# A gated two-branch encoder block on one core: a drain and the gates' combinations are placed behind the product pairs, a wait asks for five drains, and spills and refetches go in halves

### What is the reference?

```python
h = rmsnorm(x, norm_gain[l])                                   # 256 x 4096
proj = jnp.einsum('bsd,dn->bsn', h, w_in[l])
qa, ka, va, za, qb, fb, ib, zb, ga, gb = jnp.split(proj, SPLIT_POINTS, axis=-1)
a = window_sink_attention(qa, ka, va, attn_sinks[l]) * jax.nn.silu(za)     # 256 x 2048
ob = hgrn2_chunkwise(qb, fb, ib, lower_bounds[l])
...
b = ob.astype(x.dtype) * jax.nn.silu(zb)                                   # 256 x 2048
y = (jax.nn.sigmoid(ga) * jnp.einsum('bsc,cd->bsd', a, w_up_attn[l])
     + jax.nn.sigmoid(gb) * jnp.einsum('bsc,cd->bsd', b, w_up_hgrn[l]))
x = x + jnp.einsum('bsd,de->bse', y, w_out[l])
return rmsnorm(x, final_norm_gain)
```

### What was edited?

Five edits. (1) In blocks 1 to 3 and 5 to 7, `drain 5` of the block before moves from ahead of the first quad's sums to behind its four subtractions; in block 4, whose first five tiles are plain, to behind the fourth tile of that stretch (tile 4). `drain 4` moves ahead of the subtraction of the tile it followed. (2) PE's first quad waits for five drains and no longer six. (3) `mix_step` is called after a quad and no longer after a plain tile, with other places in its tables. (4) `save` becomes two DMAs of 512 KB, after tiles 6 and 11 in place of one of 1 MB after tile 8; each waits for six drains as before. (5) The two DMAs of a `fetch` go out after tiles 9 and 19 and no longer both after tile 12.

```diff
+EMPTIED = 5
...
-MIX_X = {(5, 3): 0, (5, 8): 1, (5, 13): 2, (6, 3): 3}
...
+MIX_X = {(4, 1): [0], (4, 2): [1], (5, 0): [2], (5, 1): [3]}
+MIX_SUM = {(5, 2): [0], (6, 0): [1], (6, 1): [2], (6, 2): [3]}
...
+SAVE_AT = [6, 11]
+FETCH_AT = [9, 19]
...
-            def save(b):
+            def save(b, t):
 
                 sp.wait_ge(drained, DRAINS * (b + 1))
-                sp.dma_start(saved[b], cols_u[:, :, :, :].rearrange("p t two n -> p (t two n)")).then_inc(spilled[b], 16)
-
-            def fetch(g):
+                sp.dma_start(saved[b][:, t * 2 * BLK:(t + 1) * 2 * BLK], cols_u[:, t, :, :].rearrange("p two n -> p (two n)")
+                             ).then_inc(spilled[b], 16)
+
+            def fetch(g, i):
...
-                if 0 < b <= UPS and k == SAVE_AT:
-                    save(b - 1)
-                if G0 <= b < O0 and k == FETCH_AT:
-                    fetch(b - G0)
+                if 0 < b <= UPS and k in SAVE_AT:
+                    save(b - 1, SAVE_AT.index(k))
+                if G0 <= b < O0 and k in FETCH_AT:
+                    fetch(b - G0, FETCH_AT.index(k))
...
                 if start and b:
-                    pe.wait_ge(drained, DRAINS * b)
+                    pe.wait_ge(drained, DRAINS * (b - 1) + EMPTIED)
...
                 if p == 0 and i == 0:
-                    drain(b - 1, 3)
-                if p == 0 and i == 1:
-                    for d in (4, 5):
+                    for d in (3, 4):
                         drain(b - 1, d)
+                if p == 0 and i == (3 if b < G0 else 1):
+                    drain(b - 1, 5)
...
                         rest_plain(b, k)
                         mix_up(b, k)
-                        mix_step(b, k)
...
                     if quad:
                         for i in (S_HI, S_B11, S_T41, S_T23):
                             rest_quad(b, p, i)
+                        mix_step(b, p)
+                        if p == 0 and 0 < b < G0:
+                            drain(b - 1, 5)
```

More of the change, by code:

```diff
@@ L189 @@
 UP_ORDER = [1, 2, 3, 0]
-MIX_X = {(5, 3): 0, (5, 8): 1, (5, 13): 2, (6, 3): 3}
[L191 to L195, removed]
+MIX_X = {(4, 1): [0], (4, 2): [1], (5, 0): [2], (5, 1): [3]}
+MIX_SUM = {(5, 2): [0], (6, 0): [1], (6, 1): [2], (6, 2): [3]}
+MIX_HI = {(7, 2): 0, (7, 3): 1, (7, 6): 2, (7, 7): 3}
+MIX_LO = {(7, 0): [0], (7, 1): [1, 2], (7, 2): [3]}
+SAVE_AT = [6, 11]
+FETCH_AT = [9, 19]
 Y_AT = {2: 1, 5: 2, 9: 3, 13: 4, 16: 5, 19: 6, 21: 7}
@@ L629, in fetch @@
                 sp.wait_ge(y_done, g)
[L630 to L634, removed]
+                sp.wait_ge(spilled[i * HALF + (g + 1) // 2], 32)
+                pair = saved[i * HALF + (g + 1) // 2].rearrange("p (t two n) -> p t two n", t=TT, two=2)
+                sp.dma_start(uab[:, g % 2, i, :].rearrange("p (t n) -> p t n", t=TT), pair[:, :, (g + 1) % 2, :]
+                             ).then_inc(u_landed[g % 2], 16)
             fgain_rows = final_norm_gain.rearrange("(a d) -> a d", a=1).broadcast_to([P, D])
@@ L1276, in keep_x @@
                     if b:
-                        act.wait_ge(spilled[b - 1], 16)
+                        act.wait_ge(spilled[b - 1], 32)
                     if b == 1:
@@ L1829, in mix_up, with mix_step @@
                     nc.vector.tensor_tensor(lo, up_x[:, i, :, :], hi.bitcast(F32), ALU.subtract).then_inc(up_lo_done, 1)
-            def mix_step(b, k):
-                if (b, k) in MIX_X:
-                    i = MIX_X[b, k]
+            def mix_step(b, p):
+                for i in MIX_X.get((b, p), []):
                     view, first = [(t1_of, G_PAIR + 1), (t1_of, G_PAIR), (t0_of, G_PAIR), (t0_of, G_PAIR + 1)][i]
@@ L1837, in mix_step @@
                                             ).then_inc(mix_x_done, 1)
-                if (b, k) in MIX_SUM:
-                    i = MIX_SUM[b, k]
+                for i in MIX_SUM.get((b, p), []):
                     x22, x21, x11, x12 = (mix_x[:, c, :, :] for c in range(4))
@@ L1853, in mix_step @@
                     m.then_inc(mix_summed, 1)
-                if (b, k) in MIX_LO:
-                    i = MIX_LO[b, k]
+                for i in MIX_LO.get((b, p), []):
                     dve.wait_ge(mix_hi_done, i + 1)
```

### What did one profiled run look like?

The page is one execution under the profiler, slowest core; times in us unless marked ns, Lnnn a source line. Parts: engine busy times, 40 slices in busy tenths (PEclk is TensorE's granted clock), DMA queues, the critical chain, the costliest instruction groups (busy, mean ns, idle before and its releaser), DMA issues.

```text
span 2575.7 us, 34973 instructions
## 1 busy us (share of the span) xinstructions
PE 2554.5 (99%) x11839; PEld 2111.1 (82%) x11839; DVE 2153.8 (84%) x3936; ACT 1509.1 (59%) x2212; POOL 0.2 (0%) x4
## 2 busy tenths in 40 slices
PE   9999999999999999999999999999999999999998
PEld 8888888888888888888888887888888888888886
DVE  6676897897887778878778899899999999988885
ACT  6556666666666555555555555555555555655554
POOL 0000000000000000000000000000000000000000
PEclk9999999999999999999999999999999999999999
DMA  7665555555655555555566666766666666666655
GB/s 257 191 194 183 185 180 187 184 182 183 188 181 182 185 176 184 177 182 179 181 201 233 222 224 214 244 197 220 221 215 215 206 211 220 196 222 227 226 196 218
DMA packets 235271, 519.71 MB, mean 202 GB/s; under 512 B 15905, under 2 KB 16113, under 8 KB 234097
## 3 DMA queue, kind: packets, MB, share of 16 engines
q1 hardware_dynamic: 234896, 517.75, 62.2%
q10 hardware_dynamic: 224, 0.03, 0.0%
HBM read 505.14 MB, written 12.58 MB: 201 GB/s over the span
## 4 chain that ended last, share of the span: by engine, by line
PE 94%; DVE 4%; DMA 1%; issue 0%; ACT 0%; ACTq 0%; DVEq 0%
PE acc L701 16%; PE acc L702 16%; PE acc L705 16%; PE lev L871 4%; PE lev L875 4%; PE lev L872 4%; PE acc L886 3%; PE acc L882 3%; PE acc L883 3%; PE mis L875 2%; PE mis L872 2%; PE outp L872 2%; PE mis L871 2%; PE outp L875 2%; PE outp L871 2%; PE lev L886 1%
## 5 line engine op out<-in xcount | busy, mean ns | idle before, releaser
L971 ACT ACTIVATE w_hi<-raw 128x512 fp32r<-128x512 f32 x928 | 577.9, 630 | 474.6 <-PE acc L705 448.5
L1406 DVE TENSOR_TENSOR w_lo<-raw,w_hi 128x512 fp32r<-128x512 f32 x928 | 632.7, 689 | 241.9 <-ACT w_hi L971 233.8
L701 PE MATMUL acc<-w_hi,h_hi 128*128 128x512 f32 x1840 | 725.3, 394 | 0.2 <-DVE h_lo L1624 0.2
L702 PE MATMUL acc<-w_hi,h_lo 128*128 128x512 f32 x1840 | 716.8, 390 | 0.0
L705 PE MATMUL acc<-w_lo,h_hi 128*128 128x512 f32 x1840 | 567.0, 389 | 0.0
L705 PEld LDWEIGHTS acc<-w_lo,h_hi 128*128 128x128 f32 x1840 | 345.4, 188 | 73.3
L701 PEld LDWEIGHTS acc<-w_hi,h_hi 128*128 128x128 f32 x1840 | 345.6, 188 | 69.4 <-issue 0.4
L702 PEld LDWEIGHTS acc<-w_hi,h_lo 128*128 128x128 f32 x1840 | 345.6, 188 | 68.6
L1882 DVE TENSOR_TENSOR lo_g<-raw_g,w_hi 128x1024 fp32r<-128x1024 f32 x146 | 178.0, 1221 | 17.5 <-ACT w_hi L1253 17.0
L1253 ACT ACTIVATE w_hi<-raw_g 128x1024 fp32r<-128x1024 f32 x146 | 152.9, 1058 | 28.9 <-PE mis L886 11.7
L875 PE MATMUL lev<-lo_g,h_hi 128*128 128x512 f32 x416 | 161.8, 389 | 0.0
(11 more groups left out here) (602 smaller groups left out, 4567.1 us busy)
## 6 DMA issues: line engine op xcount, KB each, us to landing
raw<-in_w_in_dram SPq DMA_DIRECT2D x448, 512.0 KB, 3.5
raw_g<-in_w_in_dram SPq DMA_DIRECT2D x224, 512.0 KB, 3.8
raw_g<-in_w_out_dram SPq DMA_DIRECT2D x96, 512.0 KB, 4.8
raw_g<-in_w_up_attn_dram SPq DMA_DIRECT2D x64, 512.0 KB, 4.8
raw_g<-in_w_up_hgrn_dram SPq DMA_DIRECT2D x64, 512.0 KB, 4.9
raw<-in_w_out_dram SPq DMA_DIRECT2D x32, 512.0 KB, 3.2
saved<-cols_u SPq DMA_DIRECT2D x8, 1024.0 KB, 8.2
uab<-saved SPq DMA_DIRECT2D x14, 512.0 KB, 6.7
```

The costliest lines, as they stand in the source:

```text
L701: nc.tensor.matmul(o, l_hi[:, kt, tok], w_hi[:, s, :], start=kt == 0, stop=False)
L702: nc.tensor.matmul(o, l_lo[:, kt, tok], w_hi[:, s, :], start=False, stop=False)
L971: nc.scalar.activation(w_hi[:, k % RING, :], raw[:, (k // 2 + shift) % RING, k % 2, :], ACT.Copy).then_inc(hi_ready, 1)
L1406: nc.vector.tensor_tensor(w_lo[:, k % RING, :], raw[:, (k // 2 + shift) % RING, k % 2, :], w_hi[:, k % RING, :].bitcast(F32), ALU.subtract ...
```

### How long did it take before?

| | |
|---|---|
| time, median of 3 runs | 2579.97 us (2579.26 to 2580.35) |
| the profiled execution | 2577.52 us, of which the span from first to last instruction 2575.7 us |
| PE busy | 2554.5 us, 99% of the span |
| DVE busy | 2153.8 us, 84% |
| ACT busy | 1509.1 us, 59% |
| chain that ended last | PE 94%, DVE 4%, DMA 1% |

### Did it help?

Run time went up by 1.3%.

The changed kernel took 2611.83 us (median of 4 runs, 2610.80 to 2612.95) against 2579.68 us before (median of 4 runs, too): the ratio is 1.0127, with a 95% interval of 1.0115 to 1.0139. It is slower by 32 us. The profiled execution took 2611.02 us, its span is 2609.2 us.

The account below looks back on a forecast made before the run. PE, busy 99% of the span, was taken as the bound, so only its waits count; 15.8 + 15.2 + 4.3 - 2.7 = +32.6 us on the profiled 2577.5 gave 2610.1, median 2612 us, range 2600 to 2632.

Parts of the forecast that it names:

- The stake: PE's eleven waits for a quad's first subtraction: 13.2 us, 0.5% of the time, the most the change can save.
- restarts: At each PE wait for a first subtraction: a cost of 0.29 us beyond what its row shows.
- The savings: Blocks 1 to 3 and 5 to 7, drain 5 and combinations behind the quad: 7.8 us; fetches in halves: 2.7 us.
- a possible loss ahead of pairs: Gate blocks, half fetches two tiles ahead of a pair's: loss bounded at 4 us, against a gain of up to 5.5.
- The hold: SP's queue behind tile 6: the store's wait for late drain 5 holds the loads of tiles 7 to 11 for 12 us.
- The rival by which loads pass the wait: SP's queue: tiles 7 to 11 land as before, leaving only a 10.5 us gain, 2569.5 us; chance 0.05.
- Block 8's hold: Block 8: tile 7 issued some 4 us late but hidden; if not, 1 to 2 us once.
- The three waits: PE in block 1, for tile 7, tile 8's subtraction and the next pair's first: 5.55 us, 6.0 with restarts.
- the signs named in the forecast: Blocks 1 to 7: a PE wait of 2 to 5 us for ACT ahead of tile 7, and two short ones for DVE.
- The clock: PE after the long waits: clock falls to half, seven blocks lose 2.72 us each, +19 us, 2631 us; chance 0.16.
- The sum: Whole kernel: 15.8 + 15.2 + 4.3 us lost in up blocks, 2.7 gained by fetches: +32.6 us.

Follow-up runs that it names:

- The best three variants: The changed kernel with half stores after tiles 11 and 13 (2566.21 us), whole stores after tile 11 (2565.72 us), or half stores on GpSimd's queue (2566.53 us).
- the run with later stores: The changed kernel with its two half stores after tiles 11 and 13 instead of 6 and 11: 2566.21 us, ratio 0.9952 to the kernel before.
- the clock held up: The changed kernel with 16 matmuls of zeros on PE ahead of tile 7 in blocks 1 to 3 and 5 to 7: 2610.20 us, ratio 1.0127.

### Why was the prediction right, step by step?

**The stake.** The eleven waits were put at 13.2 us with restarts. The best three variants gain 10 to 12 us on the kernel before, with 0.5 to 1.8 us of such waits left.

**The savings.** Forecast 7.8 us for drain 5 and the combinations, and 2.7 us for the fetches, 10.5 us together; the run with later stores gained 12.0 (9.0 to 16.0 by its interval). Taken apart: drain 5 4.1 us (4.5 forecast; the two runs differ in the stores' place too), combinations 1.4 us (3.3 forecast, inside the interval, and 3.4 us in the blocks that they touch), fetches 3.4 us (2.7 forecast). For the fetches I had halved the gain against a possible loss ahead of pairs; alone they left no gate wait in the profiled run, and in the changed kernel two, 1.3 us together.

**The hold.** This was the decisive step and the queue's order made it certain. SP stood 12.3 us where 12 was forecast, and the store went out at 1355.65 (1356.0). The wait sat in the issuing queue: in block 1 tile 7's load went out 0.37 us behind the store, 12.7 us after tile 6's, and with the stores on GpSimd's queue the loads were free. The Trainium skill (DMA: Bandwidth & Descriptors, Anatomy of one DMA — SWDGE (gpsimd) path) states that a semaphore wait happens on the issuing sequencer, and these runs agree. The rival by which loads pass the wait is ruled out. Block 8's hold, which the forecast called hidden, reached PE nowhere: the long waits are those of blocks 1 to 7.

**The three waits.** Forecast 3.95, 0.75 and 0.85 us in block 1; by the rows 3.04, 0.19 and 0.55, and the slow matmuls between make up the difference: the block lost 5.6 us where 5.25 was forecast. Two sizes were off, in opposite senses. The half store landed 2.9 us after its issue, not 4.8, and tile 7 4.8 us after its own, at 1360.8 and not 1362.1. The forecast took 4.8 us for a lone load, but that is the median of 64 loads, those in backlogs among them. Behind tile 7 the backlog of block 1 landed at 1.2, 1.9 and 1.8 us a load, not 1.3, and tile 10 at 1365.7 (1366.1 forecast). SP issued these loads 0.48 to 0.77 us apart, so its issuing did not set that pace; what did is not shown:

```profile
saved<-cols_u SPq DMA_DIRECT2D x1, 512.0 KB, 2.9
raw_g<-in_w_up_attn_dram SPq DMA_DIRECT2D x1, 512.0 KB, 4.8
raw_g<-in_w_up_attn_dram SPq DMA_DIRECT2D x1, 512.0 KB, 5.6
raw_g<-in_w_up_attn_dram SPq DMA_DIRECT2D x1, 512.0 KB, 6.7
raw_g<-in_w_up_attn_dram SPq DMA_DIRECT2D x1, 512.0 KB, 7.9
```

These are the issues at 1355.65, 1356.02, 1356.50, 1357.27 and 1357.83 (tiles 7 to 10 behind the store) in the changed kernel. Since the end of the chain hangs on tile 10, the block's cost came out near; that the two errors cancel is luck. Other blocks differ: in blocks 2, 3, 6 and 7 the store landed after 3.2 to 3.7 us and tile 7 5.8 to 6.6 us after its issue, and the first wait was 4.2 to 5.6 us. Here are the two issues of block 6, the worst, which lost 5.65 us where 4.6 was forecast:

```profile
saved<-cols_u SPq DMA_DIRECT2D x1, 512.0 KB, 3.4
...
raw_g<-in_w_up_hgrn_dram SPq DMA_DIRECT2D x1, 512.0 KB, 6.6
```

So of the signs named in the forecast, the long waits of 2 to 5 us fit but for block 4's 1.1 and block 6's 5.6 us, and the two short ones came in blocks 1 and 4 alone.

**The clock.** It was a rival at +19 us, for 0.16. The mechanism came: six falls. The price did not: with the clock held up the time is the same, and the seven blocks lost 35.3 us in that run's profile, against 36.6. The rival's working left out that the second and third waits stand behind the fall and take up nearly all that it costs.

**The sum.** The up blocks lost 36.6 us (35.3 forecast) and the rest gained about 3, against 2.7: 33.5 us in the spans, where 32.6 was forecast, and 32.2 us between the medians.

### What carries over to other kernels?

When a step moves, list every wait that names its semaphore, and for each the queue that the wait stands in: here a store on the load queue, whose data nobody needed soon, held the queue for some 12 us a block with five loads behind it. That cost 45 us, nearly four times what the whole change saves with its stores later (12 us). Place such a store where the queue is idle anyway, or on a queue with nothing behind it. Before adding a price to a stall (a slower clock, a restart), look at which wait ends next: if that one hangs on something else, most of the price may be hidden in it.

### What did the runs show of the hardware?

The first half stores of blocks 1 to 7, 512 KB from SBUF to DRAM and issued 11 to 13 us after the load before them, landed 2.9 to 3.7 us after their issue; tile 6's loads of the same size in these blocks took 3.9 to 4.8 us. The clock fell after waits shorter than the gap at the program's end (4.2 us), and not by a wait's length alone. In the run with stores after tiles 8 and 13, PE waited as follows in blocks 2 and 7:

```profile
1410.44 0.69 PE L876 MATMUL lev<-lo_g,a_hi 128*128 128x512 f32 x1 [2.81 <-DVE lo_g L1880]
...
1637.60 0.50 PE L876 MATMUL lev<-lo_g,b_hi 128*128 128x512 f32 x1 [3.04 <-DVE lo_g L1880]
```

The granted clock right after the first, shorter wait, and right after the second:

```profile
1411.00:1413.50 2.50, 2.50 (x8) 1.92 (x7) 2.38 (x3) 1.75 (x2) 0.00 (x0) 0.50 0.24 90
...
1638.00:1640.00 2.00, 1.72 (x8) 1.06 (x6) 1.86 (x3) 1.09 (x2) 0.00 (x0) 1.00 0.62 238
```

It fell to half after 2.81 us and stayed up after 3.04.
